# A transformer block with routed experts: one-hots made right behind the count, the plan of extra blocks between the first pair's products, 16 places for loads

## What was changed

**The order behind the count.** `plan_blocks` is split. `place_tokens` makes only the places; `make_hot(0)` follows right behind it, without the wait for `planned`. `count_blocks` stands behind `make_hot(0)`. The rest of the plan is `find_blocks` in three steps: on PE behind `up(0, 0)`, behind `up(0, 1)` and behind `turn_hidden(0)`; on DVE behind the first gather's copies, behind the first pair's product and behind its `hidden_T`. It works in other memory, since its old banks are in use by then. PE waits for `planned` before the first `scatter`. `lower_bounds` and `gains` stand behind pair 1. ACT no longer makes `work`, a plain copy of the normed tokens (two ACTIVATEs at L1320), which only extra blocks read; where there are such blocks, DVE makes it in their branch.

**The places.** Three stretches of SBUF that stand idle during the experts are lent to the loads: `k_T`, the last scratch tile together with `gate_tok`, and the low half of `normed_T`. There are 16 places, and load m waits for the use of load m - 16. Load 13 waits for the last scores of the mixer's attention, load 14 for the turn of its linear attention, load 15 for the logits. To make room, both one-hots now lie in the high half of `normed_T`, and the router's squares go to another scratch tile.

```diff
-SLOTS_OF_LOADS = RING + CHUNKS
+LENT = 3
+SLOTS_OF_LOADS = RING + CHUNKS + LENT
...
+        slots += [flat(k_T[:, :, :]), lent(0, lent_scratch), lent(1, lent_normed)]
...
-        hot_of = [flat(x[:, 0:4, :]).rearrange("p (t s) -> p t s", t=TT) for x in (normed.hi, normed.lo)]
+        hot_of = [flat(normed.hi[:, 4 * i:4 * i + 4, :]).rearrange("p (t s) -> p t s", t=TT) for i in range(2)]
...
 # tensor_program, experts
                 gather(0)
                 for pair in range(pairs):
                     up(pair, 0)
+                    if pair == 0:
+                        find_blocks(0)
                     up(pair, 1)
+                    if pair == 0:
+                        find_blocks(1)
                     if pair:
+                        if pair == 1:
+                            e.wait_ge(*W("planned"))
                         scatter(pair - 1)
                     place(pair)
                     turn_hidden(pair)
+                    if pair == 0:
+                        find_blocks(2)
...
 # scalar_program
             def norm(r, dst, gain):
-                room = silus if r[:3] == "ffn" else gain_row
+                room = silus if r[:3] in ("ffn", "rou") else gain_row
...
-                for t in range(TT):
-                    e.activation(work[:, t, :], resid[:, t, :], ACT.Copy, scale=rms_of("router")[:, t:t + 1]).then_inc(
-                        *M("work", t))
+
+            def lower_bounds():
...
+                    if pair == 1:
+                        lower_bounds()
...
 # vector_program
-                e.wait_ge(*W("planned"))
                 make_hot(0)
+                count_blocks()
                 gathered(0)
+                find_blocks(0)
...
+                    if pair == 0:
+                        find_blocks(1)
                     e.wait_ge(*W("hidden_turned", pair))
...
                     e.tensor_copy(hidden_T, turned_bank(pair)[:, :]).then_inc(*M("hidden_T", pair))
+                    if pair == 0:
+                        find_blocks(2)
...
+                    if pair == 1:
+                        lower_bounds()
+                        gains()
...
-            plan_blocks()
-            lower_bounds()
-            gains()
+            place_tokens()
             experts()
...
 # sync_program, load_expert
+                elif slot < RING + CHUNKS:
+                    e.wait_ge(*W("chunk_used", base["ffn1_0"] - CHUNKS + m - RING))
+                elif slot == RING + CHUNKS:
+                    e.wait_ge(*W("att_scored", "mix", ATT_HEADS - 1))
+                elif slot == RING + CHUNKS + 1:
+                    e.wait_ge(*W("turned", "gla", 1))
                 else:
-                    e.wait_ge(*W("chunk_used", base["ffn1_0"] - CHUNKS + m - RING))
+                    e.wait_ge(*W("routing_tensor", "logits"))
```

More of the change, by code:

```diff
@@ L283, in expert_slot @@
     place = m % SLOTS_OF_LOADS
-    return place if place < RING else RING + (n_chunks + place - RING) % CHUNKS
+    if place < RING or place >= RING + CHUNKS:
+        return place
+    return RING + (n_chunks + place - RING) % CHUNKS
 def expert_user(m):
@@ L340, in build, with lent @@
         vec_at, n_vec = vector_columns()
-        arena = sb("arena", P, SLOTS_OF_LOADS * UNIT)
-        arena_at = nc.sbuf_base - SLOTS_OF_LOADS * UNIT * 4
-        slots = [arena[:, i * UNIT:(i + 1) * UNIT] for i in range(SLOTS_OF_LOADS)]
+        def lent(i, offset):
+            return nc.alloc_sbuf_tensor_at(f"lent_{i}", [P, UNIT], F32, offset=offset)[:, :]
+        arena = sb("arena", P, (RING + CHUNKS) * UNIT)
+        arena_at = nc.sbuf_base - (RING + CHUNKS) * UNIT * 4
+        slots = [arena[:, i * UNIT:(i + 1) * UNIT] for i in range(RING + CHUNKS)]
         ring = slots[:RING]
@@ L1891, in route_tokens, with place_tokens @@
                 settled(last)
-            def plan_blocks():
+            def place_tokens():
                 rank = loose[2]
                 place = plan[:, 0:2 * N_EXPERTS].rearrange("p (t e) -> p t e", t=TT)
-                by_expert = plan[0:N_EXPERTS, 64:128]
-                count, more, begin = (by_expert[:, i:i + 1] for i in range(3))
                 e.wait_ge(*W("routing_tensor", "counted"))
@@ L1900, in plan_blocks @@
                                                chosen[:, :, :], ALU.add, ALU.mult))
-                e.tensor_scalar(slot_of[:, :, 0:N_EXPERTS], place, -1.0, None, ALU.add)
+                e.tensor_copy(plan[0:N_EXPERTS, 64:65], rank[0:N_EXPERTS, 2 * N_EXPERTS:2 * N_EXPERTS + 1])
+                settled(e.tensor_scalar(slot_of[:, :, 0:N_EXPERTS], place, -1.0, None, ALU.add))
+            by_expert = plan[0:N_EXPERTS, 64:128]
+            count, more, begin = (by_expert[:, i:i + 1] for i in range(3))
@@ L1919, in plan_blocks @@
-                b = loose[1]
-                shifts = plan[:, 152:152 + EXTRA]
-                e.wait_ge(*W("routing_tensor", "extra_found"))
-                settled(e.tensor_scalar(shifts, b[:, 32:32 + EXTRA], 1.0, None, ALU.add))
-                for t in range(TT):
-                    e.tensor_tensor(slot_of[:, t, N_EXPERTS:], b[:, t * 8:t * 8 + EXTRA], shifts, ALU.subtract)
-                    e.tensor_copy(gate_of_block[:, t, N_EXPERTS:], b[:, (TT + t) * 8:(TT + t) * 8 + EXTRA])
-                e.tensor_copy(extra_expert[:, :], b[0:1, 40:41 + EXTRA]).then_inc(*M("planned"))
+                found = y_banks[1]
@@ L1988, in extra_blocks @@
                 with e.If(more > 0):
+                    e.wait_ge(*W("scattered", pairs - 1))
+                    for t in range(TT):
+                        last = e.tensor_tensor(by_columns(work[:, t, :]), by_rows(work_split.hi[:, t, :].bitcast(F32)),
+                                               by_rows(work_split.lo[:, t, :].bitcast(F32)), ALU.add)
+                    last.then_inc(*M("extra_vector", "extra_tokens"))
                     for b in range(EXTRA):
```

85 lines of the change are left out of this document (50 added, 35 removed).

## The program it belongs to

```python
def hier_moe(n, w_grp, b_grp, w_exp, b_exp, w1, w3, w2):
    x = n.reshape(M, D)                                  # 256 x 1024
    g_idx = argmax(x @ w_grp + b_grp)                    # one of 4 groups
    top_v, top_i = top_k(expert logits of that group, 2) # 2 of its 8 experts
    gate = softmax(top_v) * g_prob
    ...
    def expert_block(args):                              # 32 experts
        hb = silu(x[toks] @ w1[e]) * (x[toks] @ w3[e])   # w1, w3: 1024 x 512
        return hb @ w2[e]                                # w2: 512 x 1024
    ...
    out = zeros.at[row_tok].add(y * row_w)               # back to the tokens
```

## Where the time went without the edit

| | |
|---|---|
| three runs | 1959.36, 1959.76 (median), 1960.78 us |
| profiled execution | 1957.88 us, of which the span of the engines' work is 1956.0 us |
| granted clock of TensorE, mean | 0.966 of full speed |
| busy, share of the span | PE 91%, PEld 70%, DVE 55%, ACT 39%, POOL 2% |
| moved by DMA | 428.16 MB, mean 219 GB/s |

### One profiled run, no edit

The page is one execution under the profiler, slowest core; times in us unless marked ns, Lnnn a source line. Parts: engine busy times, 40 slices in busy tenths (PEclk is TensorE's granted clock), DMA queues, the critical chain, the costliest instruction groups (busy, mean ns, idle before and its releaser), DMA issues.

```text
span 1956.0 us, 23596 instructions
## 1 busy us (share of the span) xinstructions
PE 1786.6 (91%) x9558; PEld 1360.3 (70%) x9558; DVE 1080.1 (55%) x1468; ACT 764.9 (39%) x1121; POOL 38.1 (2%) x32
## 2 busy tenths in 40 slices
PE   7988799889898889998889999999999798989997
PEld 6856444343343378888779778888888778978886
DVE  5654311111110177777865477777777785547775
ACT  6444211101010154446445454445445644554443
POOL 0000000000000000000300000000000020000000
PEclk9977799999999989999999999999999899999999
DMA  9414399999999965563345246554555434525540
GB/s 337 143 43 151 156 421 421 421 421 421 421 421 421 408 225 194 194 210 126 123 143 179 87 163 194 186 187 153 194 194 173 155 93 166 173 87 171 190 156 33
DMA packets 194976, 428.16 MB, mean 219 GB/s; under 512 B 9888, under 2 KB 136112, under 8 KB 170288
## 3 DMA queue, kind: packets, MB, share of 16 engines
q1 hardware_dynamic: 192976, 422.92, 59.4%
q10 hardware_dynamic: 1888, 3.67, 0.6%
HBM read 425.52 MB, written 1.05 MB: 218 GB/s over the span
## 4 chain that ended last, share of the span: by engine, by line
PE 71%; DMA 13%; DVE 9%; ACT 4%; issue 3%; DVEq 0%; ACTq 0%; SPq 0%
PE loose_banks L557 17%; DMA arena<-in_expert_w 13%; PE loose_banks L561 8%; PE bank L536 8%; PE bank L537 7%; PE bank L538 7%; PE loose_banks L865 6%; DVE chunk_lo L1553 2%; PE loose_banks L536 2%; PE loose_banks L538 2%; PE loose_banks L537 2%; PE loose_banks L902 2%; PE loose_banks L602 1%; ACT chunk_hi L1145 1%; PE loose_banks L842 1%
## 5 line engine op out<-in xcount | busy, mean ns | idle before, releaser
L1553 DVE TENSOR_TENSOR chunk_lo<-arena,chunk_hi 128x1024 fp32r<-128x1024 f32 x416 | 509.6, 1253 | 163.0 <-ACT chunk_hi L1145 160.4
L557 PE MATMUL loose_banks<-normed_T,chunk_hi 128*128 128x512 f32 x1408 | 495.3, 396 | 4.6 <-DVE normed_T L1596 4.6
L1145 ACT ACTIVATE chunk_hi<-arena 128x1024 fp32r<-128x1024 f32 x416 | 424.3, 1051 | 136.7 <-PE bank L538 70.4
L561 PE MATMUL loose_banks<-normed_T,chunk_lo 128*128 128x256 f32 x1408 | 364.6, 279 | 0.0
L557 PEld LDWEIGHTS loose_banks<-normed_T,chunk_hi 128*128 128x128 f32 x1408 | 257.9, 188 | 55.9 <-issue 5.6
L561 PEld LDWEIGHTS loose_banks<-normed_T,chunk_lo 128*128 128x128 f32 x1408 | 265.3, 188 | 15.9
L536 PE MATMUL bank<-chunk_hi,mix_T_hi 128*128 128x512 f32 x512 | 203.0, 396 | 12.5 <-issue 7.0
L537 PE MATMUL bank<-chunk_lo,mix_T_hi 128*128 128x512 f32 x512 | 200.4, 391 | 0.0
L538 PE MATMUL bank<-chunk_hi,mix_T_lo 128*128 128x512 f32 x512 | 200.2, 391 | 0.0
L1384 ACT ACTIVATE scratch<-scratch 128x256 f32<-128x256 f32 x88 | 36.8, 418 | 322.0 <-DVE scratch L2034 322.0
L1968 DVE TENSOR_TENSOR scratch<-scratch,loose_banks 128x512 f32<-128x512 f32 x16 | 11.0, 689 | 228.3 <-issue 214.1
(11 more groups left out here) (330 smaller groups left out, 2418.3 us busy)
## 6 DMA issues: line engine op xcount, KB each, us to landing
arena<-in_expert_w SPq DMA_DIRECT2D x192, 1024.0 KB, 24.1
arena<-in_ffn_w SPq DMA_DIRECT2D x132, 1024.0 KB, 5.3
arena<-in_w_in SPq DMA_DIRECT2D x32, 1024.0 KB, 6.9
arena<-in_xa_wkv SPq DMA_DIRECT2D x16, 1024.0 KB, 5.3
arena<-in_w_out SPq DMA_DIRECT2D x12, 1024.0 KB, 5.7
arena<-in_xa_wq SPq DMA_DIRECT2D x8, 1024.0 KB, 5.0
arena<-in_xa_wo SPq DMA_DIRECT2D x8, 1024.0 KB, 5.0
k_T<-in_mem ACTq DMA_DIRECT2D x2, 1024.0 KB, 4.9
```

Of the source, the lines that this page charges most:

```text
L557: return e.matmul(halves, w.hi[:, k, :], src.both[:, k, :, :], start=(k == 0), stop=(k == DT - 1), skip_group_check=True)
L561: return e.matmul(halves[:, 0, :], w.lo[:, k, :], src.hi[:, k, :], start=False, stop=False, skip_group_check=True)
L1145: e.activation(chunk_part(c, chunks[c % CHUNKS].hi), chunk_source(c), ACT.Copy).then_inc(*M("chunk_hi", c))
L1553: e.tensor_tensor(lo, chunk_source(c), hi.bitcast(F32), ALU.subtract).then_inc(*M("chunk_lo", c))
```

## Expected

The prediction took the stream of expert loads, at 421 GB/s, to bound the expert stage, plus a fixed tail. Gains of 9.7 + 7.5 = 17.2 us gave a forecast of 1942.5 us, range 1939 to 1948.

## Timing with the edit

Faster: a run takes 0.92% less time than it did.

The changed kernel took 1941.97 us (median of four runs, 1938.71 to 1944.64), the kernel before 1959.56 beside it. The ratio is 0.9908, 95% interval 0.9893 to 0.9922. The forecast was 1942.5 us. The profiled execution took 1944.64 us, its span is 1942.8.

The account below looks back on a forecast made before the run.

Parts of the forecast that it names:

- Part 1: Start of the expert stage: one-hots, gather, first product and first free place come 9.7 us earlier.
- rival A: Clock stays at 0.50 through gather and first half of `up(0, 0)`, costing 3.3 and up to 3.65 us; chance 0.10.
- Part 2: Expert loads: three more land ahead of the first use, so the stream is 7.5 us shorter.
- B: Lent places bring nothing since load 13, 14 or 15 lands late; only the start is left, 1950 us; chance 0.05.
- C: No change: the stage ends earlier, but something behind it ends when it did; 1956 to 1964 us; chance 0.03.
- D: Slower: loads into lent places are slow; at 1 us extra each, 16 us slower (1975); chance 0.02.
- Part 3: Plan inside the first pair: PE 1 to 3 us later at `down(0)`, within 3.6 us reserve; costs nothing, 1 us at worst.
- Part 4: Bounds, gains, dropped copies: bounds take some 4.4 us on ACT, in its idle gap ahead of pair 2's silu; costs nothing.
- What PE must catch up: Expert stage: PE's waits for loads shrink by 8.5 to 10.5 us, from 32 to 22 to 24 us.
- The sum: Whole kernel: earlier start 9.7 plus fewer loads 7.5 gives 17.2 us gain, and a median of 1942.5 us.

Follow-up runs that it names:

- e1: The changed kernel with 13 places (no lent places), so that only the earlier start is left: 1951.57 us, 0.9949 of the kernel before.
- e2: The changed kernel with 16 places, but plan, bounds and gains ahead of the one-hots as before: 1949.08 us, 0.9945 of the kernel before.
- e3: The changed kernel with one lent place (14 places): 1945.82 us, 0.9928 of the kernel before.
- e5: The changed kernel with 40 more matmuls on PE right ahead of `down(0)`: 1947.88 us, 0.9935 of the kernel before.
- e12: Changed kernel, first gather only pairs 0 and 1, code shifted by 192 unexecuted instructions, dense loads from fifth held until experts' result added: 1936.00 us.
- e9: The changed kernel with 16 matmuls (64 instructions) added in PE's branch for extra blocks, which is not taken: 1946.66 us, 0.9938.

## Looking back

### Why the prediction was right

**Part 1** held: 9.8 us net of the mixer against 9.7, and e1 shows that nothing behind the first product moves with it. The clock took the course of the earlier trace rows: 0.51 for the first 4 us of the gather, then 1.00, so rival A falls. The Trainium skill (TensorE: Matmul & The Clock Gate, part 1) says that the number of matmuls at the low level differs from run to run; the traces agree, but within eight to ten matmuls in the first gathers of 512 columns, so that little hung on it.

**Part 2** held: 7.56 us in e2 against 7.5. Rivals B (e2, e3), C (the tail is unchanged) and D fall. Only the stream's return to 421 GB/s was forecast too early, at about 218; from there to 228 it moved 388. For D, the page's list of issues after shows that a load into a lent place lands as soon as one into the arena:

```profile
arena<-in_expert_w SPq DMA_DIRECT2D x156, 1024.0 KB, 26.4
lent<-in_expert_w SPq DMA_DIRECT2D x24, 1024.0 KB, 26.0
k_T<-in_expert_w SPq DMA_DIRECT2D x12, 1024.0 KB, 26.7
```

**Part 3** was right that the plan costs nothing at the end. Its terms were off: 0.83 us on PE in place of 1 to 3, as the clock was at 1.00 and the gap of 0.83 us ahead of `down(0)` is gone, and a reserve that e5 puts at 2.0 to 3.3 us ahead of the plan (0.83 + 1.2 to 2.5) in place of 3.6.

**Part 4** held. The bounds stand on ACT from 262.50 to 266.91, ahead of the silu of pair 2 at 268.00, for which ACT still waits 1.09 us for PE.

**What PE must catch up** was mis-sized: its waits for loads fell to 27.2 us, not to 22 to 24. The middle shrank by 6.1 us rather than 7.5, the plan took 0.83 rather than 1 to 3, and 1.6 us came out of other waits of PE: "issue" ahead of `down` (10.8 to 10.0) and ACT (1.5 to 0.7). These are 3.2 to 5.2 of the 3.6 to 5.6 us that the forecast is off.

**The sum**: 17.2 us forecast. The adding came 16.57 us earlier in the profiled execution; 0.6 of that is the mixer, so 16.0 are the change. The missing 1.2 lies in the middle: about half of it is the slower restart of the stream shown above, the rest falls at the stream's end and stays open. The medians differ by 17.6. That they come nearer to the forecast than the stage does is luck of the mixer and of the second block, which vary by 3 us and more between executions.

### What to carry to other kernels

Where a stream of loads bounds a stage, its end is its start plus its length: look for what holds its first free place, and for idle memory that lets loads leave it. Work put between the first products was free here up to the time by which the freed places run ahead of the stream, and cost its full time beyond (e5). Before you blame a change for a few us, look for PE waits that the trace puts down to "issue" right behind a branch: code that isn't executed can move them.

### What the runs showed of the hardware

Behind the jump over the code for extra blocks, PE started 1.33 (e12) to 9.08 us (e9) after DVE had started on the data that it needs; the same instructions, moved by 64 in PE's program, started 6.3 us later (2.80 to 9.08), and 5.4 of them came back when the loads were held. The program comes in packets of 16.3 KB (1.29 MB in 79 packets in the changed kernel); that the place of the target in such a packet decides is argued, not shown. The granted clock stayed at 0.50 through a whole gather of 32 matmuls of 128 columns (7.0 us), and fell from 1.00 to it again 0.9 us into a second such gather, behind 3 us of short matmuls. At 0.50, matmuls of 128 and of 256 columns both started 0.21 us apart, those of 512 columns 0.43. A stream of loads that restarts after a pause doesn't always come up in the same way: from 5 to 11 us behind the first product the same loads moved 1.99 MB in one execution and 2.25 in another.
